# Spreading cumulated decays over the partitions: four-byte products against rows split into three bf16 parts

## The diff under test

The cumulated decays of a pair are also made as rows: two float32 products with the heads on 8 output partitions and the 128 tokens of a chunk along the columns. ScalarE and GpSimd split these rows into three bf16 parts (high, middle, low), and ScalarE writes the parts to partitions 0, 32 and 64 of `cs3`. In X one bf16 product per head over 96 rows, with a selection matrix broadcast as weights, sums the three parts and spreads them over the partitions. The rows and remainders lie in `r32`, a buffer of the MLP.

```diff
+    for r in (0, 32, 64):
+        c[r:r + 8, CS_SEL:CS_SEL + 8] = np.eye(8, dtype=np.float32)
...
+    sel3 = take(BF16, [128, 8])
+    cs3 = take(BF16, [128, 256])
...
+    csf, cr1, cr2 = r32[0][0:8, 0:256], r32[0][0:8, 256:512], r32[1][0:8, 0:256]
+    cmid = r32[1][0:8, 256:384].bitcast(BF16)
...
 # TensorE, stage S, step 5
                 e.matmul(out=ab(1)[:, 16:32], lhsT=ones128, rhs=flat(a_sb[p % 2]), start=True, stop=True).then_inc(p_cs, 1)
-                a_free[1] = (a_cst, p + 1)
+                for a in range(2):
+                    mm = e.matmul(out=ab(1)[0:8, 64 + a * 128:192 + a * 128], lhsT=a_sb[p % 2][:, a, :], rhs=U128,
+                                  start=True, stop=True)
+                mm.then_inc(p_csT, 1)
+                a_free[1] = (a_csf, 2 * (p + 1))
...
 # TensorE, stage X, step 0
-                pe.wait_ge(o_a, p + 1)
+                pe.wait_ge(a_csf, 2 * (p + 1))
+                pe.wait_ge(a_cs3, 2 * (p + 1))
...
                         mm = e.matmul(out=bb(bk)[:, hh * 128:(hh + 1) * 128],
-                                      lhsT=a_sb[p % 2][:, a, h:h + 1].broadcast_to([128, 128]), rhs=U128,
+                                      lhsT=sel3[0:96, h:h + 1].broadcast_to([96, 128]),
+                                      rhs=cs3[0:96, a * 128:(a + 1) * 128],
                                       start=False, stop=True, skip_group_check=True)
...
 # ScalarE, stage S, step 5
-                act.wait_ge(p_cs, p + 1)
+                act.wait_ge(p_csT, p + 1)
...
                 e.activation(out=cst.rearrange("p c a b -> p (c a b)"), in_=ab(1)[:, 0:32],
                              func=AF.Copy).then_inc(a_cst, 1)
+                act.wait_ge(p_L, 4 * p)
+                act.wait_ge(o_aT, 16 * max(p - 1, 0))
+                e.activation(out=csf, in_=ab(1)[0:8, 64:320], func=AF.Copy).then_inc(a_csf, 1)
+                e.activation(out=cs3[0:8, :], in_=ab(1)[0:8, 64:320], func=AF.Copy).then_inc(a_csf, 1)
...
                 e.activation(out=dte, in_=dte, func=AF.Exp).then_inc(a_dte, 1)
+                act.wait_ge(o_cr, 2 * p + 1)
+                e.activation(out=cmid, in_=cr1, func=AF.Copy).then_inc(a_cmid, 1)
+                act.wait_ge(a_cmid, p + 1)
+                e.activation(out=cs3[32:40, :], in_=cmid, func=AF.Copy).then_inc(a_cs3, 1)
+                act.wait_ge(o_cr, 2 * p + 2)
+                e.activation(out=cs3[64:72, :], in_=cr2, func=AF.Copy).then_inc(a_cs3, 1)
...
 # GpSimd, stage S, step 5
+                pool.wait_ge(a_csf, 2 * (p + 1))
+                e.tensor_tensor(out=cr1, in0=csf, in1=cs3[0:8, :], op=ALU.subtract).then_inc(o_cr, 1)
                 pool.wait_ge(a_cst, p + 1)
                 e.tensor_tensor(out=dte, in0=cst[:, 1], in1=cst[:, 0], op=ALU.subtract).then_inc(o_dte, 1)
...
+                pool.wait_ge(a_cmid, p + 1)
+                pool.wait_ge(o_cr, 2 * p + 1)
+                e.tensor_tensor(out=cr2, in0=cr1, in1=cmid, op=ALU.subtract).then_inc(o_cr, 1)
```

More of the change, by code:

```diff
@@ L70 @@
 CO_N = 640 + 32
-CS_IDENT, CS_NEGL, CS_OH = 0, 128, 256
-CS_N = 256 + 384
+CS_IDENT, CS_NEGL, CS_OH, CS_SEL = 0, 128, 256, 640
+CS_N = 640 + 8
 def _consts():
@@ L368, in build @@
         sem("o_negcs"), sem("a_dte"), sem("o_ddt"))
+    p_csT, a_csf, o_cr, a_cmid, a_cs3 = (
+        sem("p_csT"), sem("a_csf"), sem("o_cr"), sem("a_cmid"), sem("a_cs3"))
     p_xs, a_xs, p_B, a_B, p_BC, a_BC, a_sz = (
@@ L1149, in setup @@
             e.memset(small, 0.0)
+            e.memset(cs3, 0.0)
             dve.wait_ge(d_const, 96)
             e.tensor_copy(out=ident_bf, in_=csetup[:, CS_IDENT:CS_IDENT + 128])
+            e.tensor_copy(out=sel3, in_=csetup[:, CS_SEL:CS_SEL + 8])
             e.tensor_copy(out=ones_bf, in_=consts[0:1, CO_ONES:CO_ONES + 128])
```

## The computation

```python
def segsum(a):
    T = a.shape[-1]
    cs = jnp.cumsum(a, axis=-1)
    diff = cs[..., :, None] - cs[..., None, :]
    mask = jnp.tril(jnp.ones((T, T), dtype=bool))
    return jnp.where(mask, diff, -jnp.inf)

# in ssd_mixer, with nc = L // CHUNK chunks
Adt = (dt * A).reshape(Bn, nc, CHUNK, SSD_N_HEADS).transpose(0, 3, 1, 2)
A_cs = jnp.cumsum(Adt, axis=-1)
Lmat = jnp.exp(segsum(Adt))
cb = jnp.einsum("bclhn,bcshn->bhcls", Cc, Bc) * Lmat
y_diag = jnp.einsum("bhcls,bcshp->bclhp", cb, X)
```

## Baseline

| | |
|---|---|
| time, median of 3 runs | 3056.25 us (3055.65 to 3059.08) |
| the profiled execution: its own time / span of its slowest core | 3052.18 us / 3050.6 us |
| TensorE products busy | 2225.7 us, 73% of the span |
| VectorE busy | 1736.8 us, 57% |
| ScalarE busy | 1559.9 us, 51% |
| GpSimd busy | 1090.3 us, 36% |
| granted TensorE clock, mean of each core | 0.893 to 0.899 |

### One profiled run, no edit

How to read it: one execution, slowest core, us unless ns; L and a number is a source line. 1 busy time by engine, 2 the same in 40 slices (tenths; PEclk the granted TensorE clock), 3 DMA queues, 4 the chain that set the end, 5 groups by cost and what they waited for, 6 DMA issues and landing times.

```text
span 3050.6 us, 46235 instructions; the slowest of 8 cores (3037.8 to 3050.6 us)
## 1 busy us (share of the span) xinstructions
PE 2225.7 (73%) x14573; PEld 1367.0 (45%) x14573; DVE 1736.8 (57%) x3131; ACT 1559.9 (51%) x2719; POOL 1090.3 (36%) x931
## 2 busy tenths in 40 slices
PE   1000749898989798886687979798989898883867
PEld 0000627464646373642435645555555453632525
DVE  1000083848696979889300445567787979899000
ACT  2212455556556565654454555555656554743542
POOL 0221045353535241442322535353435251422433
PEclk9999869898989899898797979898979898896988
DMA  6998516565545463543245655565544553531345
GB/s 179 309 315 287 171 49 208 184 203 186 188 161 192 145 187 118 174 137 104 90 138 178 209 194 188 192 196 185 195 158 164 179 170 122 190 111 69 125 152 200
DMA packets 141039, 526.45 MB, mean 173 GB/s; under 512 B 15361, under 2 KB 18433, under 8 KB 138754
## 3 DMA queue, kind: packets, MB, share of 16 engines
q1 hardware_dynamic: 134210, 498.86, 50.1%
q0 software_dynamic: 6592, 24.64, 2.0%
HBM read 480.45 MB, written 42.99 MB: 172 GB/s over the span
## 4 chain that ended last, share of the span: by engine, by line
PE 52%; DVE 15%; ACT 12%; DMA 10%; issue 6%; POOL 4%; SPq 0%; ACTq 0%; DVEq 0%; POOLq 0%
PE be L776 11%; DVE arena L1227 11%; PE be L789 10%; PE be L511 8%; DMA arena<-w_down 5%; PE be L754 3%; PE al L612 3%; PE be L574 2%; PE al L628 2%; PE al L609 2%; PE be L695 2%; DMA arena<-w_in 1%; ACT arena L955 1%; DMA arena<-x 1%; PE al L665 1%
## 5 line engine op out<-in xcount | busy, mean ns | idle before, releaser
L1227 DVE TENSOR_SCALAR_CACHE_REDUCE arena<-arena 128x384 int8<-128x384 f32 (+6 forms) x728 | 1045.5, 1473 | 1.1 <-issue 1.1
L1194 DVE SCALAR_TENSOR_TENSOR arena<-al,arena 128x512 f32<-128x512 f32 (+3 forms) x320 | 213.6, 670 | 671.6 <-ACT al L945 653.3
L776 PE MATMUL be<-arena 128*128 128x256 bf16 x4096 | 487.6, 276 | 10.6 <-ACT arena L1095 9.2
L789 PE MATMUL be<-arena 128*128 128x512 bf16 x2048 | 487.9, 386 | 5.9 <-DMA arena<-wblk 5.4
L955 ACT ACTIVATE arena<-al 128x1024 bf16<-128x1024 f32 x272 | 277.9, 1022 | 369.9 <-PE al L612 258.1
L776 PEld LDWEIGHTS be<-arena 128*128 128x128 bf16 x4096 | 395.2, 99 | 85.8 <-issue 31.8
L1409 POOL TENSOR_TENSOR arena<-arena 128x512 bf16<-128x512 f32 x256 | 266.0, 1042 | 439.7 <-ACT arena L1095 438.9
L789 PEld LDWEIGHTS be<-arena 128*128 128x128 bf16 x2048 | 203.6, 100 | 252.4 <-issue 26.6
L511 PE MATMUL be<-arena 128*128 128x256 bf16 x2048 | 267.0, 295 | 7.1 <-DMA arena<-wblk 5.7
L1095 ACT ACTIVATE arena<-be 128x512 f32<-128x512 f32 x256 | 152.8, 597 | 196.4 <-PE be L776 191.8
L521 PE MATMUL be<-arena 128*128 128x128 bf16 x256 | 29.6, 303 | 291.3 <-ACT arena L867 266.3
(11 more groups left out here) (180 smaller groups left out, 3326.5 us busy)
## 6 DMA issues: line engine op xcount, KB each, us to landing
arena<-wblk SPq DMA_DIRECT2D x752, 512.0 KB, 4.5
arena<-x SPq DMA_DIRECT2D x64, 512.0 KB, 4.5
arena<-w_up SPq DMA_DIRECT2D x8, 2048.0 KB, 36.3
arena<-w_down SPq DMA_DIRECT2D x8, 2048.0 KB, 37.3
out<-arena SPq DMA_DIRECT2D x32, 512.0 KB, 3.0
arena<-w_in SPq DMA_DIRECT2D x8, 1408.0 KB, 20.9
wblk<-arena POOLq DMA_DIRECT2D x20, 512.0 KB, 11.7
wblk<-arena POOLq DMA_DIRECT2D x8, 1024.0 KB, 17.6
```

The costliest lines, as they stand in the source:

```text
L776: mm = e.matmul(out=bb(k % 2)[:, f * 256:(f + 1) * 256], lhsT=wv[:, kc, f * 128:(f + 1) * 128], rhs=hnT[:, kc, :], start=(kc == 0), stop=( ...
L789: mm = e.matmul(out=bb(2 * a + nh), lhsT=aT[:, 4 * fg + f4, a * 128:(a + 1) * 128], rhs=w[:, f4, :], start=(fg == 0 and f4 == 0), stop=(fg ...
L1194: e.scalar_tensor_tensor(out=Sc, in0=ab(2 * (n % 2) + half)[:, 0:wd], scalar=wI[p % 2][:, a, h:h + 1], in1=pert[:, c:c + wd] if h == 0 els ...
L1227: e.tensor_scalar(out=junk8[:, a, 0:n], in0=S2[:, a, 0:n], scalar1=thr[:, a:a + 1], scalar2=None, op0=ALU.is_ge, op1=ALU.add, accum_out=cn ...
```

## A guess before measuring

The prediction took TensorE, and for a short stretch of each pair ScalarE, to bound the kernel around the change. A saving of 31 us and added waiting of 21 us gave -10 us: 3046 us, range 3028 to 3064 us.

## On the chip

Faster: a run takes 0.69% less time than it did.

The kernel after the change takes 3036.84 us (median; before on the same chip 3059.08 us). The ratio of after to before is 0.9931, with a 95% interval of 0.9909 to 0.9954: about 21 us faster. The forecast was 10 us faster. Both medians are over five executions, of which two in each case were slow ones (3104.89 us and more) and are left out of the ratio.

What follows compares the result with a forecast made beforehand.

Steps and rivals of the forecast that it cites:

- What bounds the kernel there: Around the change: TensorE, 52% of the chain that ended last, and ScalarE for a short stretch of each pair.
- The saving: In X: four heads take 0.25 to 0.43 us, not 0.89; saves 29 to 41 us, 26 to 37 at the end.
- The allowance for the weight load: In X's bf16 products: time added for loading weights, within the estimate of 0.25 to 0.43 us a group.
- The upper price: In X: the most a 128-row bf16 product was taken to cost, 1.51 / 16 = 0.09 us.
- The wait: At TensorE's raw-keys product: ScalarE's next copy starts 2.0 us later, 1.7 us a pair exposed in 12 of 16 pairs, 20 us.
- The rows: On TensorE: two more four-byte products that make the rows, claimed to hide in the wait for the raw keys.
- The sum: Over the whole kernel: -31 us saved and +21 us added make -10 us; chance of faster 0.58.
- The strongest way to the other side: In X and ScalarE's line: products at 0.15 us save only 18 us, copies cost 32 us; 3070 us; slower 0.22.

## Looking back

### Why the direction was right and the size was not

**The main cause.** The kernel became about 21 us faster (ratio 0.9931, 0.9909 to 0.9954) because TensorE's products that spread the cumulated decays take 16.0 us in place of 59.2 us. With the float32 products put back and everything else of the change left in place, the kernel was slower than before the change (ratio 1.0047, 1.0018 to 1.0076). The gain of 43 us is half eaten by what the split brings: a wait of TensorE for ScalarE and the rows themselves.

**What bounds the kernel there: right.** The forecast held that nearly all of the products' time lies on the chain that ended last and that nine tenths of what they save reach the end. With the products put back, 42.6 us of TensorE's time made the kernel 39.1 us longer, 92% (net of other lines that moved by up to 7 us either way).

**The saving: mis-sized.** The forecast took 0.25 to 0.43 us for four heads in bf16, in place of 0.89 us, and a saving of 29 to 41 us. Measured were 0.23 us for four heads, 0.055 to 0.06 us a product, and 43.3 us in all. The allowance for the weight load was not needed: with weights broadcast from one column and 96 rows deep, four products took the 0.22 to 0.23 us that four 128 x 128 bf16 products took in the kernel before (0.23 us). The upper price, 0.09 us a product, came from 16 transposes during which the mean granted clock was 0.66, so part of it was the slow clock. The Trainium skill, "FP8 and Floating Point Precision", TensorE Precision Notes, counts four passes through the array for a true float32 product. The trace agrees with a factor of four: 0.89 / 4 = 0.22 us a head in float32 against 0.055 to 0.06 us in bf16. "TensorE: Matmul & The Clock Gate" of the Trainium skill, Back-to-back issue gap, gives some 81 ns for a sustained 128-column product with its weight load, and 56 ns without the load; the trace shows 55 to 60 ns with the load, and the measurement decides.

**The wait: right in cause and place, its size partly by luck.** The forecast counted ScalarE's and GpSimd's new instructions ahead of the copy of the raw keys, 2.0 us, and took TensorE's next product, the one that reads those keys, to start 1.7 us later in 12 of 16 pairs, 20 us (21 in its sum). Measured were 1.74 us of idle time in 12 pairs, 20.9 us. But that product started 2.53 us later, as three pieces were off, all to the same side. ScalarE's line grew by 2.2 us (from 2.98 to 5.21 us between its first copy of the decays and the end of the copy of the raw keys). It began 0.4 us later, as that first copy now waits for the rows. And the 0.3 us between the copy's end and the product, read as slack, held only 0.08 us of it: 0.26 us stayed when the product did wait for the copy. The idle time came out at 1.74 us because TensorE spends a part of the 2.53 us on the rows. Moving the split to where ScalarE is idle removed the wait and made the kernel another 17.0 us faster from the first copy of the decays to the end.

**The rows: wrong.** The forecast let the two extra float32 products hide in that wait. They stand ahead of it, take 8.9 us on TensorE in all and hold up ScalarE's line. From the first product of the cumulated decays to the product that reads the raw keys a pair took 6.61 us, where before it was 4.08 us: 2.53 us lost a pair, not 1.7. With the split moved away, so that only the rows were left there, it took 4.71 us: 0.63 us of the 2.53 are the rows, the other 1.90 the wait, of which the profile counts 1.74 us as idle.

**The clock: missing from the sum.** The z projection, which the change does not touch, fell from 78.2 to 61.8 us. Behind an idle time of 3.7 us, the same in both kernels, TensorE worked in one pair at the 1.2 GHz level for 5.5 us before and for 3.3 us after. It is not the products: with float32 put back the z projection stayed at 63.0 us. It is not the wait alone: added to the kernel before, the wait gave 5.9 us there, and with the wait removed 7.8 of the 16.3 us stayed. What shifts is when the idle time begins after the clock's last rise: in the median 14.5 us before and 17.2 us after, later by about the 2.53 us that the rows and the wait add ahead of it. Five kernels with 104 such idle times each agree: at 14.2 to 14.8 us the z projection of a pair took 5.5 to 5.7 us in all five, and at 16.8 to 17.5 us 4.2 to 4.4 us with bf16 and with float32 products alike. The step can be sharp: in one execution with the split moved, 15.1 us gave a slow stretch of at least 6.6 us and 15.3 us none. So the change itself moved the moment; that it moved to a better one was luck, and the rule behind the dependence stays open. The Trainium skill, "TensorE: Matmul & The Clock Gate", What's actually happening, says of a kernel's start that the number of products that run slow depends on the phase of the clock's gate there, and differs from run to run of one kernel; behind the idle times here it differed from pair to pair of one execution.

**The sum.** The forecast was -31 + 21 = -10 us, and the kernel gained 21 us. The saving on TensorE was 43.3 us, 12 us more than the 31 us taken, and the clock gave 16 us that nobody had counted; 9 us of rows and some 11 us spread over many other lines went the other way. That only 10 us lie between the forecast and the result is in part luck: the clock's term and those against it were all uncounted. The strongest way to the other side, that broadcast weights would hold a bf16 product at 0.15 us and ScalarE's line would grow by 2.5 us in 14 pairs, did not come about: it was 0.06 us, and 2.2 us in 12 pairs.

### What to carry to other kernels

Price a float32 product on TensorE at four bf16 ones of the same columns (here 0.22 against 0.055 to 0.06 us for 128), and where its operand can be split exactly into bf16 parts on few partitions, one bf16 product over the stacked parts takes its place at a quarter of the time. Then look at where the split stands in the order of the engine that makes it: here seven short instructions ahead of a copy that TensorE was just about to need cost 21 us of waiting, and the same seven at a place where ScalarE was idle anyway left no wait there. Ask of every short instruction that is added to an in-order queue which product waits for the next thing in that queue, and how much slack that had.

### What the runs showed of the hardware

- TensorE's clock is sensitive to sub-microsecond shifts of the work before an idle time: with 3.7 us of idle time in every case, the stretch at 0.50 of the clock was at least 6.6 us, 3.3 us or nothing, and 32 products of the z projection took 5.34, 4.40 or 3.66 us. An idle time that began 15.1 or 15.3 us after the clock's last rise made a difference of 1.7 us in a pair; at the same moment different kernels took the same time (95 places from five kernels: 5.5 to 5.7 us).
- An instruction on 8 partitions is hardly cheaper than one on 128: ScalarE's copy of 8 x 256 took 0.36 to 0.41 us, and one of 128 x 256 0.38 us; GpSimd's subtraction of 8 x 256 took 0.66 us, and its product of 128 x 256 before took 0.73 us. The rows save TensorE's time, not that of the engines that split them.
